# Time mixing: the second chunk's output products and their copy placed behind the transposes of the next tile

**Profiler page.** One profiled execution on the slowest core, in us unless ns is written; L12 is line 12 of the kernel. 1 busy time (PEld: TensorE's weight loads), 2 busy tenths in 40 slices (PEclk: granted clock), 3 DMA queues, 4 the chain that ended last, 5 costly groups with the idle time before them and its releaser, 6 DMA issues. The chain is left out here.

```text
span 2092.0 us, 49433 instructions; the slowest of 8 cores (2065.9 to 2092.0 us)
## 1 busy us (share of the span) xinstructions
PE 1794.0 (86%) x21973; PEld 1580.4 (76%) x21973; DVE 875.6 (42%) x1675; ACT 413.5 (20%) x942; POOL 705.8 (34%) x397
## 2 busy tenths in 40 slices
PE   6799999999999938988988999849979999968344
PEld 5799999999999927877877888738857877756221
DVE  3200122222244126777776777676662000035134
ACT  2200000000021113433433444321121000025010
POOL 3022211221142024444543443368843466400102
PEclk9788999999999969999999999979989999989677
DMA  7522234444321064132336230037303433244512
GB/s 162 136 67 70 79 128 146 142 133 136 123 70 50 24 138 84 22 77 60 60 94 180 60 60 13 14 119 237 134 8 137 157 124 124 92 142 167 157 44 80
DMA packets 126980, 211.85 MB, mean 101 GB/s; under 512 B 16485, under 2 KB 78024, under 8 KB 126402
## 3 DMA queue, kind: packets, MB, share of 16 engines
q1 hardware_dynamic: 110018, 147.37, 23.1%
q0 software_dynamic: 16064, 50.41, 9.7%
q10 hardware_dynamic: 688, 10.93, 1.9%
HBM read 145.41 MB, written 75.81 MB: 106 GB/s over the span
## 5 line engine op out<-in xcount | busy, mean ns | idle before, releaser
L206 PE MATMUL ei_ps<-ei_w_high,x_high 128*128 128x336 f32 (+11 forms) x1528 | 487.2, 319 | 31.6 <-DVE x_low L257 19.2
L206 PE MATMUL ei_ps<-ei_w_high,x_low 128*128 128x336 f32 (+11 forms) x1528 | 487.3, 319 | 0.0
L206 PE MATMUL ei_ps<-ei_w_low,x_high 128*128 128x336 f32 (+11 forms) x1528 | 486.9, 319 | 0.0
L206 PEld LDWEIGHTS ei_ps<-ei_w_high,x_high 128*128 128x128 f32 (+2 forms) x1528 | 289.0, 189 | 34.8 <-DVE x_low L257 32.5
L206 PEld LDWEIGHTS ei_ps<-ei_w_low,x_high 128*128 128x128 f32 (+2 forms) x1528 | 289.0, 189 | 2.3
L206 PEld LDWEIGHTS ei_ps<-ei_w_high,x_low 128*128 128x128 f32 (+2 forms) x1528 | 288.8, 189 | 2.2
L186 POOL TENSOR_TENSOR ei_w_high<-ei_w,ei_one 128x2720 fp32r<-128x2720 f32 (+4 forms) x12 | 53.9, 4492 | 505.3 <-PE ei_ps L206 496.8
L411 PE MATMUL oi_ps<-oi_w_high,x_high 128*128 128x512 f32 (+1 forms) x352 | 142.6, 405 | 14.2 <-POOL oi_w_low L382 6.3
L411 PE MATMUL oi_ps<-oi_w_low,x_high 128*128 128x512 f32 (+1 forms) x352 | 140.4, 399 | 0.0
L411 PE MATMUL oi_ps<-oi_w_high,x_low 128*128 128x512 f32 (+1 forms) x352 | 140.4, 399 | 0.0
L280 DVE TENSOR_TENSOR ei_stage<-ei_ps,ei_mu 128x336 f32<-128x336 f32 (+5 forms) x85 | 42.8, 504 | 222.7 <-PE ei_ps L206 222.7
(11 more groups left out here) (282 smaller groups left out, 3267.3 us busy)
## 6 DMA issues: line engine op xcount, KB each, us to landing
oi_w<-in_odd_w_in POOLq DMA_DIRECT2D x8, 2048.0 KB, 9.1
em_rkv<-s_p SPq DMA_DIRECT2D x32, 384.0 KB, 5.2
em_rkv<-s_p_before POOLq DMA_DIRECT2D x32, 384.0 KB, 6.3
s_p<-oi_stage SPq DMA_DIRECT2D x42, 256.0 KB
s_p<-ei_stage SPq DMA_DIRECT2D x60, 168.0 KB
s_p_before<-ei_stage SPq DMA_DIRECT2D x60, 168.0 KB
ei_x_in<-in_xT SPq DMA_DIRECT2D x15, 512.0 KB, 5.8
out_kv_sample<-in_cache ACTq DMA_DIRECT2D x15, 512.0 KB, 4.4
```

The costliest lines, as they stand in the source:

```text
L206: mm = nc.tensor.matmul(ps[n % NB][0:rows, 0:cw], x[:, k, lo:lo + rows], w[:, k, :], start=(k == 0 and i == 0), stop=(k == KD - 1 and i == 2))
```

**Old kernel.**

- time, median of 3 runs: 2085.99 us (2085.26 to 2089.5)
- the profiled execution: 2094.04 us, span 2092.0 us on the slowest core (core 2)
- spans of the 8 cores: 2065.9 to 2092.0 us
- first and last time-mixing product (L1137, L1226): 793.5 to 1353.5 us
- PE, whole span: 1794.0 us busy (86%)
- from 1213 to 1245 us: PE, DVE, ACT, POOL busy: 29.70, 24.93, 13.33, 15.62 of 32 us
- granted TensorE clock there: 1.00

**Reference program.**

```python
def wkv7_scan(r, decay, k, v, kk, a, s0):
    def step(S, inp):
        r_t, w_t, k_t, v_t, kk_t, a_t = inp
        sa = jnp.einsum('bhij,bhj->bhi', S, -kk_t)
        S = (S * w_t[:, :, None, :] + sa[..., None] * (kk_t * a_t)[:, :, None, :]
             + v_t[..., None] * k_t[:, :, None, :])
        return S, jnp.einsum('bhij,bhj->bhi', S, r_t)
    xs = tuple(jnp.moveaxis(t, 1, 0) for t in (r, decay, k, v, kk, a))
    s_final, ys = lax.scan(step, s0, xs)
    return jnp.moveaxis(ys, 0, 1), s_final
```

**Patch.** In ScalarE's and in TensorE's list of a step, the second chunk's stage 3 and its copy are moved: the 32 matmuls from between the transposes of b and z to behind those of r, ahead of `products`; the copy from ahead of the level-5 copies to behind the two copies of transposes.

```diff
@@ scalar
                      (rec_rhs, t - 1, 1), (rec_u, t - 1, 1), (new_tx, t, 4), (prep_tanh, t + 2), (prep_sq, t + 2),
-                     (rec_y, t - 1, 1), (new_tx, t, 5), (turned, t + 1, 0), (turned, t + 1, 1)])
+                     (new_tx, t, 5), (turned, t + 1, 0), (turned, t + 1, 1), (rec_y, t - 1, 1)])
@@ tensor
-                     (level_y, t, 5), (turn, t + 1, "b"), (rec, t - 1, 1, 3), (turn, t + 1, "z"), (level_tx, t, 5),
-                     (turn, t + 1, "k"), (turn, t + 1, "r"), (products, t + 1, 0), (products, t + 1, 1)])
+                     (level_y, t, 5), (turn, t + 1, "b"), (turn, t + 1, "z"), (level_tx, t, 5),
+                     (turn, t + 1, "k"), (turn, t + 1, "r"), (rec, t - 1, 1, 3), (products, t + 1, 0), (products, t + 1, 1)])
```

**Effect.** The kernel now needs 1.1% less time.

| | before | after |
|---|---|---|
| time, median | 2087.74 us (4 runs) | 2066.41 us (4 runs, 2063.78 to 2067.79) |
| ratio after to before | | 0.9894, 95% interval 0.9873 to 0.9915 |
| span of the slowest core | 2092.0 us (core 2) | 2065.7 us (core 1) |
| mean span of the 8 cores | 2078.1 us | 2056.4 us |
| first to last start of the L1137 products fed by em_bT, mean of 8 cores | 535.0 us | 515.0 us |

The kernel is about 22 us faster (17.8 to 26.5 by the interval). The forecast was 11.5. The last line of the table places the gain: 20.0 us lie between the first and the last tile's `products`, in time mixing; the length there differs by 5.5 us among the cores before and by 8.8 after, so the mean of eight is used.

What follows compares the result with a forecast made beforehand. TensorE's order of work was taken to bound a time-mixing step. 15 steps x (0.72 + about 0.1) = 12 us, less 0.5, gave about 11.5 us, from 2086.0 to about 2074.5 us; range 2070 to 2082.

Steps and rivals of the forecast that it cites:

- What bounds the step: Time mixing: TensorE is busiest, 29.7 of 32 us in undisturbed stretches, and its order of work sets a step's length.
- Once: Near a step's end TensorE runs dry once, after the transposes: 0.72 us waiting for ScalarE's copy of the last one.
- The wait for ScalarE's copy, 0.72 us a step: Ahead of the products TensorE waits for em_zr; the moved output products cover it fully, 0.72 us in each of 15 steps.
- The wait for the first mask: VectorE's mask before the blocks-of-two products should start about 0.9 us earlier, so that wait does not take the gain back.
- The change of shape: Output products leave the run of transposes unbroken; 0.17 us idle ahead of them can go, counted as about 0.1 a step.
- No new wait for the level-5 masks: Level-5 products need Ym, masks ending at 1224.38; TensorE would reach them about 1224.8, so no new wait there.
- The last tile's small loss of 0.5 us: The last tile's step has no products behind the y copy and may lose about 0.5 us.
- Points of one step and the next lie about 28.6 us apart: Time mixing on TensorE: matching points of one step and the next lie about 28.6 us apart.

**Why the prediction came out right in direction and half in size.**

**The main cause.** TensorE sets the length of a time-mixing step. Before the change the second chunk's output products stood in the open, ahead of the transposes of k, and behind those transposes TensorE stood idle twice: 0.72 us for ScalarE's copy of the transposes, and 0.31 us for VectorE's first mask of the next tile, ahead of the first products that need it (L1151, the "blocks of two"). Moved behind the last transposes, the 0.93 us of output products fit into those 1.03 us of idle time: from the transposes of k to the blocks-of-two products a step takes 4.56 us before and 4.55 after. Both times these products start 0.06 us behind the end of VectorE's mask, so it is VectorE's chain that ends last there, and the idle time ahead of them went from 0.31 to 0.12 us. What is saved is the whole place that they had, 1.28 us (3.38 to 2.10 us from the transposes of b to those of k): their own 0.93 us and 0.35 us for breaking into the run of transposes. 15 steps of 1.29 us are 19.4 us, and from the first to the last tile's products the mean of the cores is 20.0 us shorter. The timed gain is 22 us, 17.8 to 26.5. With one quarter of the products put back between the transposes of b and z, and the wait for ScalarE still fully hidden, an undisturbed step is 0.35 us longer again (31.24 to 31.59) and the timed gain 9.4 us smaller (some 3 to 15).

**What bounds the step: right but for one word.** The prediction said that TensorE's order sets the step and that it ran dry once near its end, for 0.72 us. The wait is gone and the time went with it. "Once" was wrong: the wait for VectorE's mask follows it.

**The wait for ScalarE's copy, 0.72 us a step: right.** With the output products put only between the transposes of k and r, this wait stays and the kernel is as slow as before (ratio 0.9996).

**The wait for the first mask: the term that was left out.** The prediction moved VectorE's mask up by 0.9 us and concluded that the wait of the blocks-of-two products for it "does not take the gain back". It left it at nothing in the sum, where it was a second place to hide work, 0.31 us a step. Measured from the level-5 masks, the mask of the next tile came 6.57 us later before and 5.25 after, 1.32 us earlier instead of 0.9. 0.19 us of the wait came from VectorE's list: with the decay scaling and bonus put behind the masks it fell to 0.12 us as well, though the kernel became 5.2 us slower by a new wait of 0.90 us a step for the level-1 masks. The last 0.12 us stay in both kernels, because the mask itself waits for the products. About 0.2 us a step of what the forecast missed follow from this: 1.03 us of idle time held 0.93 us of work, where the prediction counted 0.72.

**The change of shape, "about 0.1": the second mis-sized term.** The output products are 64x64 and the transposes 128x128. The prediction took the 0.17 us of idle ahead of them for the price and counted about 0.1. That idle time is of their weight load:

```profile
1224.22 0.20 PEld L1225 LDWEIGHTS em_b<-em_U,em_AM 64*64 64x64 f32 x4 [0.17 <-issue]
```

The rows gave more: 1.13 us lay from the first output product to the next transposes, for work that takes 0.93. With the same products put ahead of all transposes, from the level-5 masks to the transposes of k a step took 3.04 us instead of 3.39, 0.35 us less. With the products moved away altogether it took 2.11, which leaves 0.93 us for the products themselves. The Trainium skill, TensorEngine Tiling (Array Packing), Key Properties, says that changing the tiling mode, not only the tile, drains TensorE; these traces agree with a price of about 0.35 us for going into one shape and back, and show no such gap where 64x64 products follow each other. Whether the drain makes the whole gap is not shown: the code also has TensorE wait for semaphores ahead of the transposes, and the two were not separated.

**No new wait for the level-5 masks: right.** The output products used to cover VectorE's masks of level 5, and the prediction found enough time without them. TensorE reached them 1.03 us after the masks began and found them ready. The wait that could have made the kernel slower did not come. One of this kind did come at level 1, with VectorE's decay scaling and bonus behind the next tile's masks.

**The last tile's small loss of 0.5 us: right,** a wait of 0.55 us for the y copy shows once on each of the eight cores after the change, and nowhere before.

**"Points of one step and the next lie about 28.6 us apart": wrong.** An undisturbed step took 32.53 us (from the level-5 masks at 1223.63 us to those at 1256.16) and now takes 31.24. It didn't enter the sum.

**The sum.** 15 x (0.72 + 0.1) - 0.5 = 11.8, called 11.5. With the measured terms it is 15 x (0.93 + 0.35) - 0.55 = 18.65 us, so the two mis-sized terms, 0.93 for 0.72 and 0.35 for 0.1, are 0.46 us a step or 6.9 of the missing 10.5 us. What the timed median shows beyond that, about 3 us, lies within its interval (17.8 to 26.5) and isn't explained.

**What to carry to other kernels.**

Work taken out of a chain saves its whole place there, and costs only what doesn't fit into all idle times behind its new place; so add up every wait between the new place and the next fixed point, not only the first, and compare with the work moved. The sum is an upper bound: of 1.03 us here 0.12 stayed idle in nearly every full step of the kernel after and of the variants, because the mask that TensorE waits for needs TensorE's own products. Price a change of shape by how far apart the starts of its neighbours lie (1.71 us from the transposes of b to those of z before the change), less their distance without work between them (0.49, as from the transposes of k to those of r), less the work's own time (0.93): that gives 0.29 us, near the 0.35 that it cost. When a result moves on one engine, its copy must move in the other engine's list too: TensorE's half of this change alone cost 21 us, ScalarE's half alone changed nothing, and the whole gained 22.

**What the runs showed of the hardware.**

- VectorE's tensor_scalar of 128x512 (L841) took 0.42 us when it started ahead of GpSimd's tensor_tensor of the same size or beside nothing, and 1.32 to 1.37 us when GpSimd had started 0.02 to 0.19 us earlier; it then ended 0.28 to 0.29 us after GpSimd's operation ended. GpSimd's operation took 1.38 us instead of 1.27 where VectorE had been first. The Trainium skill, SBUF — State Buffer, Who interferes with whom, describes an exclusive lock on a port pair that the two share, held for a whole instruction by whoever issues first; the traces agree. A third case lies between: started 0.55 us behind GpSimd's operation, it took 0.78 us and ended 0.28 us after it. In this kernel the delay stretched L841 by 0.95 us in most steps before the change; it made the mask 0.19 us later, and so 0.19 of the 0.31 us wait.
- Breaking a run of 128x128 transposes with 64x64 products cost about 0.35 us beside the products' own time; moving the products next to other 64x64 work gave it back (3.39 to 3.04 us from the level-5 masks to the transposes of k).
